# One square root behind each of four relus, and a silu product between two scans, in a hybrid decoder block

### What is the reference?

```python
h  = rmsnorm(x)
xa, ga, q, k, v, gr, sa, sb = split(h @ w_in)
# RG-LRU: h_t = a_t * h_(t-1) + u_t
xc = causal_conv4(xa)
r, i = sigmoid(xc @ w_r + b_r), sigmoid(xc @ w_i + b_i)      # 8 blocks
log_a = -8 * r * softplus(-lam)
a, u  = exp(log_a), sqrt(-expm1(2 * log_a)) * (i * xc)
ya = gelu(ga) * scan(a, u)
yb = silu(gr) * head_rmsnorm(retention(rope(q), rope(k), v))
x  = x + (sigmoid(sa) * (ya @ w_a) + sigmoid(sb) * (yb @ w_b)) @ w_out
x  = x + relu(rmsnorm(x) @ w1)**2 @ w2
out = rmsnorm(x)
```

### What does the change do?

In the relu loop of ScalarE, the LRU factors (square roots) 0 and 1 stood both behind the relu of block 8, and 2 and 3 behind that of block 15; now one stands behind each of the relus 8, 9, 15 and 16. On VectorE the four silu products stood behind the fourth scan; now the first of them stands between the third scan and the fourth. Both act in the three main stages that have a next tile.

```diff
@@ -1386,9 +1386,8 @@
                     if u in (6, 7, 13, 14):
                         decays(nx, (6, 7, 13, 14).index(u))
-                    if u in (8, 15):
-                        factor(nx, 0 if u == 8 else 2)
-                        factor(nx, 1 if u == 8 else 3)
+                    if u in (8, 9, 15, 16):
+                        factor(nx, (8, 9, 15, 16).index(u))
                     if 20 <= u < 24:
                         gr_tanh(nx, u - 20)
@@ -1777,8 +1776,9 @@
                     rope("k", nx, 3)
                     scan(nx, 2)
+                    silu(nx, 0)
                     scan(nx, 3)
-                    for t in range(4):
+                    for t in range(1, 4):
                         silu(nx, t)
                     decayed_q(nx, 0)
```

### What did one profiled run look like?

The page is one execution under the profiler, slowest core; times in us unless marked ns, Lnnn a source line. Parts: engine busy times, 40 slices in busy tenths (PEclk is TensorE's granted clock), DMA queues, the critical chain, the costliest instruction groups (busy, mean ns, idle before and its releaser), DMA issues.

```text
span 1087.5 us, 16641 instructions; the slowest of 8 cores (1079.5 to 1087.5 us)
## 1 busy us (share of the span) xinstructions
PE 1010.2 (93%) x5221; PEld 481.5 (44%) x5317; DVE 511.4 (47%) x775; ACT 498.6 (46%) x807; POOL 456.6 (42%) x470
## 2 busy tenths in 40 slices
PE   4798869879999999999999999999999999999997
PEld 1343324334444445444444454444444454474456
DVE  2878959864655414236554142355651432440013
ACT  3778856685545533234455232344554333233211
POOL 1243225546439844025288531152786320426400
PEclk9989989989999999999999999999999999999999
DMA  8899988445969994485476844763777465569632
GB/s 180 232 238 173 201 153 136 104 178 133 192 135 163 164 222 118 155 276 160 109 141 140 189 109 167 257 199 96 155 147 166 116 173 212 119 115 165 158 105 78
DMA packets 25924, 174.78 MB, mean 161 GB/s; under 512 B 2896, under 2 KB 5072, under 8 KB 6992
## 3 DMA queue, kind: packets, MB, share of 16 engines
q0 software_dynamic: 8976, 73.93, 41.6%
q1 hardware_dynamic: 16000, 93.50, 25.6%
q10 hardware_dynamic: 864, 6.29, 1.4%
HBM read 229.28 MB, written 27.26 MB: 236 GB/s over the span
## 4 chain that ended last, share of the span: by engine, by line
PE 75%; DVE 7%; issue 6%; ACT 4%; POOL 3%; DMA 2%; another core or an unknown queue 2%; DVEq 0%; ACTq 0%; SPq 0%; POOLq 0%
PE psF L894 18%; PE psF L881 15%; PE psP L717 10%; PE psP L739 9%; PE psF L717 4%; PE psF L840 3%; PE psX L832 2%; PE psY L832 2%; DVE sb_R L1495 2%; DMA sb_wring<-wblk 2%; PE psF L739 2%; PE psS L707 2%; PE psP L873 1%; PE psF L873 1%
## 5 line engine op out<-in xcount | busy, mean ns | idle before, releaser
L881 PE MATMUL psF<-sb_h,sb_wring 128*128 128x512 bf16 x957 | 219.9, 379 | 3.5 <-ACT sb_rl L1216 2.2
L894 PE MATMUL psF<-sb_hid,sb_wring 128*128 128x512 bf16 x902 | 207.7, 379 | 1.3
L1949 POOL TENSOR_TENSOR sb_hid<-sb_rl 128x512 bf16<-128x512 f32 x128 | 137.5, 1078 | 127.9 <-ACT sb_rl L1216 127.7
L717 PE MATMUL psP<-sb_h,sb_wring 128*128 128x512 bf16 x593 | 149.2, 387 | 16.0 <-DVE sb_h L1445 10.5
L739 PE MATMUL psP<-sb_wring,sb_h 128*128 128x512 bf16 x576 | 139.7, 382 | 13.7 <-DVE sb_q_r L1522 8.2
L881 PEld LDWEIGHTS psF<-sb_h,sb_wring 128*128 128x128 bf16 x976 | 95.0, 98 | 118.9 <-issue 5.3
L1216 ACT ACTIVATE sb_rl<-psF 128x512 f32<-128x512 f32 x124 | 73.6, 596 | 140.8 <-PE psF L881 107.9
L894 PEld LDWEIGHTS psF<-sb_hid,sb_wring 128*128 128x128 bf16 x928 | 88.3, 98 | 98.6
L717 PEld LDWEIGHTS psP<-sb_h,sb_wring 128*128 128x128 bf16 x608 | 59.7, 99 | 96.0 <-issue 32.0
L1609 DVE TENSOR_TENSOR sb_x<-psF,sb_x 128x512 f32<-128x512 f32 x53 | 36.5, 689 | 134.2 <-PE psF L894 121.2
L739 PEld LDWEIGHTS psP<-sb_wring,sb_h 128*128 128x128 bf16 x592 | 57.4, 98 | 83.0 <-issue 17.4
(11 more groups left out here) (224 smaller groups left out, 1455.4 us busy)
## 6 DMA issues: line engine op xcount, KB each, us to landing
sb_wring<-scr SPq DMA_DIRECT2D x67, 1024.0 KB, 6.6
sb_wring<-wblk POOLq DMA_DIRECT2D x52, 1024.0 KB, 10.9
scr<-wblk POOLq DMA_DIRECT2D x13, 1024.0 KB, 17.6
sb_x<-xt SPq DMA_DIRECT2D x10, 1024.0 KB, 16.4
outT<-sb_x ACTq DMA_DIRECT2D x6, 1024.0 KB, 6.1
scr<-sb_wring SPq DMA_DIRECT2D x5, 1024.0 KB, 28.8
sb_x<-xt POOLq DMA_DIRECT2D x2, 1280.0 KB, 9.0
sb_x<-xt SPq DMA_DIRECT2D x4, 512.0 KB, 7.2
```

Source lines behind the costliest of these rows:

```text
L717: ins = pe.matmul(out, lhsT=w3[:, c, cols], rhs=h1(st)[:, c, :], start=(c == 0), stop=(c == 7))
L881: ins = pe.matmul(out, lhsT=w3[:, c, (u % 4) * 128:(u % 4 + 1) * 128], rhs=H[1][:, c, :], start=(c == 0), stop=(c == 7))
L894: ins = pe.matmul(out, lhsT=w3[:, f, :], rhs=hid[:, f, :], start=(f == 0), stop=(f == 31))
L1949: p.tensor_tensor(out=hid[:, u, :], in0=rl[u % 2], in1=rl[u % 2], op=ALU.mult).then_inc(sems["p_hid"], 1)
```

### How long did it take before?

| | |
|---|---|
| time, median of 3 runs | 1090.06 us (1088.38 to 1091.27) |
| the profiled execution's own time | 1089.04 us |
| its span on the slowest core | 1087.5 us (all cores 1079.5 to 1087.5) |
| TensorE matmul busy | 1010.2 us (93%) |
| VectorE busy | 511.4 us (47%) |
| ScalarE busy | 498.6 us (46%) |
| GpSimd busy | 456.6 us (42%) |
| share of TensorE in the chain that ended last | 75% |
| mean granted TensorE clock, slowest core | 0.983 |

### Faster or slower?

New time over old: 1.0077, so slower.

| | before | after |
|---|---|---|
| time, median | 1090.06 us | 1098.08 us (1097.85 to 1098.62) |
| ratio | | 1.0077, 95% interval 1.0066 to 1.0088 |
| span, slowest core | 1087.5 us | 1096.5 us |
| TensorE matmul busy | 1010.2 us | 1017.6 us |
| VectorE busy | 511.4 us | 511.4 us |

The kernel became slower by 0.77%, 8.0 us. The work of VectorE and ScalarE is unchanged. The two busy times of TensorE cannot be compared: the page before holds 5221 matmuls and the page after 5317, though the matmuls are the same, so some records are missing before.

What follows compares the result with a forecast made beforehand. TensorE was taken to share the pace with GpSimd where the change acts. Three stages at 2.2 us give 6.6 us, less up to 0.6 for the square roots, about +6 us: 1096 us expected, range 1090.5 to 1099.5.

Steps and rivals of the forecast that it cites:

- The square roots: In three stages' relu loops, splitting the square roots mostly moves TensorE's hole, gaining 0 to 0.2 us per stage.
- The silu product ahead of the fourth scan: In VectorE's queue: the first silu product, startable 4.90 us after the two scans, makes the fourth scan wait for ScalarE's tanh.
- The chain to TensorE: From fourth scan through GpSimd's output, square and relu to TensorE: product starts 2.2 us later per stage, 6.6 us over three.
- The case for a time that is not slower: Scan-to-TensorE chain: earlier tanh, uncontended scan offset its 2 us growth, giving 1088 us; chance faster 0.07, within 0.3% 0.2.

### Why the direction and the mechanism were right, and the size a quarter short

The main cause: in three of the four main stages VectorE's fourth scan now waits for a tanh of ScalarE, and GpSimd's in-order queue, with that scan's carry and output ahead of the square of block 19, turns this into a wait of TensorE. The kernel went from 1090.06 to 1098.08 us, ratio 1.0077 (1.0066 to 1.0088). With the whole change kept and only GpSimd's carry and output of the fourth scan put two squares later, it took 1091.96 us against 1092.78 us for the kernel before on the same chip, ratio 0.9991 (0.9981 to 1.0002).

- **The square roots.** The forecast was that the wait of TensorE which they cause moves to a later block, with 0 to 0.2 us gained per stage, since the relu two blocks on waits for GpSimd's square. With the square roots split and VectorE's order as before, the ratio was 0.9999 (0.9989 to 1.0009), and TensorE's waits for relus stayed at 2.2 us in total, three waits, now ahead of block 20 instead of 18. Right.
- **The silu product ahead of the fourth scan.** The forecast said that this product waits for ScalarE's tanh and not for VectorE, so that the scan is made late with it. VectorE idled 5.23 us between the third scan and the silu product, which then started only some 0.8 us earlier, relative to TensorE's products, than before. With this move alone the ratio was 1.0066 (1.0041 to 1.0090), and the waits for relus rose from 2.2 to 9.8 us. Right.
- **The chain to TensorE.** Scan, GpSimd's output, square, relu and block 23 were forecast to end about 2.2 us later per stage, 6.6 us in all, and 6 us after taking off what the square roots might gain. From the start of block 22 to that of block 24, and without the clock's part, the stages lost 2.14, 1.83 and 3.54 - 1.69 = 1.85 us, together 5.8 us; TensorE's waits say the same, 9.8 - 2.2 - 1.8 (waits on silu products, which vanish) = 5.8 us. The chain is right, and each stage's delay is somewhat less than forecast; the scan, taken at about 1.5 us, lasted 1.28 us. That the total comes so near to 6 us has some luck in it, since the square roots, for which up to 0.6 us had been taken off, gained nothing.
- **The term that was missing: TensorE's clock.** The sum took TensorE to go on at its pace behind the new wait. Behind 11 of the 24 new waits (three stages, eight cores) the granted clock fell, with means of 0.63 and 0.74 in the 5 us behind one of them. The block and the `gr` product behind that wait took 5.14 us from start to start instead of 3.45, 1.7 us more. In the same stretches of the kernel before, and of the runs with the split alone and with the later GpSimd output, none of the 24 products of block 23 per run was slowed. At 1.7 us each, 11 falls on 8 cores are about 2.3 us per core: 5.8 + 2.3 = 8.1 us, against 8.0 measured. The average over cores is an estimate of what the slowest core loses. Why these 11 and not the other 13 stays open. The length of the wait alone does not decide it: of the eight in the first stage, seven of them the longest at 2.7 us, one was followed by a fall, and of the sixteen of 2.4 us in the other two stages ten were. The measured time lies in the stated range, 1090.5 to 1099.5 us, but no term of the sum stood for this loss; that the range had room for it is luck.
- **The case for a time that is not slower** was that an earlier tanh and an undisturbed scan shorten the chain by the 2 us it grows by. The tanh came earlier by some 0.8 us, since GpSimd's carry behind the third scan took 0.18 us instead of 1.02. The undisturbed scan brought nothing: it took 1.28 us, and 1.25 us beside that carry before. The 0.8 us was in the sum already and did not suffice.

The Trainium skill, page "TensorE: Matmul & The Clock Gate", section "Part 1: The HAM clock gate (the "warmup" mystery)", describes two states of the clock gate, at 1.2 and 2.4 GHz, and the lower one as that of an idle engine. By that, a mean of 0.63 is a mixture of both within the stretch; the trace agrees in that the clock stood at 0.50 from 828.90 to 832.10 us, that each fall came at the end of a wait or directly behind it, and that it was gone within some 5 us.

### What carries over to other kernels?

Before an operation is moved ahead of another, look at what it waits for: one whose input comes late makes everything behind it in that engine's queue late, and then everything behind the consumers in their queues. Follow it to the engine that paces the kernel through each in-order queue, and where the move is wanted, move the late result's consumer in the next queue too. Add to a new wait of TensorE the chance that its clock falls behind it, which here cost about 0.7 of the wait itself (1.7 us on 2.4), in nearly half of the cases with waits of 2.3 to 2.7 us; behind the waits of 0.5 to 0.7 us in the same stages of the other kernels it never fell.

### What did the runs show of the hardware that was not expected?

VectorE's scan seems to be held by GpSimd. After the change the third scan, started at 812.42 us, took 5.27 us, and the fourth, with GpSimd idle, 1.28 us for the same shape. GpSimd's rows in the third scan's time:

```profile
812.14 1.26 POOL L1897 TENSOR_TENSOR sb_k_r<-sb_sgr 128x512 bf16<-128x512 f32 x1
813.36 1.03 POOL L1949 TENSOR_TENSOR sb_hid<-sb_rl 128x512 bf16<-128x512 f32 x1
814.36 1.25 POOL L1871 TENSOR_TENSOR sb_R<-sb_R 128x512 f32<-128x512 f32 x1
815.58 1.03 POOL L1949 TENSOR_TENSOR sb_hid<-sb_rl 128x512 bf16<-128x512 f32 x1
```

They follow each other without a gap until 816.61, and the scan ended 1.08 us after that, at 817.69: it seems to have got its turn only at the end of the row of four. The other way round, GpSimd's carry of 128x1 took 1.02 us beside the fourth scan of the kernel before, and 0.18 us after, with no scan beside it. The Trainium skill, page "SBUF — State Buffer", section "SBUF: two separate sides", says that a VectorE instruction with two SBUF inputs and a GpSimd instruction that reads SBUF share one pair of ports, which the one that starts first holds for its whole length. The durations agree with that; that a run of GpSimd instructions keeps the scan out to its end is what this row adds, and no run here tested it by itself.
